# Three parity banks for keys and values in place of four, in a hybrid attention and state-space layer

**Profile.** How to read it: one execution, slowest core, us unless ns; L and a number is a source line. 1 busy time by engine, 2 the same in 40 slices (tenths; PEclk the granted TensorE clock), 3 DMA queues, 4 the chain that set the end, 5 groups by cost and what they waited for, 6 DMA issues and landing times.

```text
span 853.7 us, 12957 instructions; the slowest of 8 cores (845.3 to 853.7 us)
## 1 busy us (share of the span) xinstructions
PE 806.0 (94%) x5231; PEld 730.8 (86%) x5231; DVE 405.9 (48%) x682; ACT 359.5 (42%) x724; POOL 191.3 (22%) x143
## 2 busy tenths in 40 slices
PE   2789989999999999999999999999999999999797
PEld 2567788888888888889998999999899999989585
DVE  4586586565657557655341423324142322414554
ACT  5555543536445356355241423324142332423442
POOL 3673031312303203213322112222211222220000
PEclk9999999999999999999999999999999999999899
DMA  8430020110101101103311011212101121210871
GB/s 226 148 121 4 23 71 7 50 29 22 50 22 28 51 1 50 50 1 108 99 51 50 26 31 51 56 50 56 51 25 32 49 58 50 56 53 5 269 266 49
DMA packets 63826, 53.33 MB, mean 62 GB/s; under 512 B 4348, under 2 KB 57784, under 8 KB 63384
## 3 DMA queue, kind: packets, MB, share of 16 engines
q1 hardware_dynamic: 63288, 50.54, 20.2%
q0 software_dynamic: 480, 1.97, 0.6%
HBM read 49.48 MB, written 3.01 MB: 61 GB/s over the span
## 4 chain that ended last, share of the span: by engine, by line
PE 85%; DVE 4%; POOL 3%; SPq 2%; ACT 2%; DMA 1%; issue 1%; DVEq 0%; POOLq 0%; ACTq 0%
PE ps L1564 19%; PE ps L1566 19%; PE ps L1565 19%; PE ps L1743 3%; PE ps L1603 3%; PE ps L1675 2%; PE ps L1586 2%; POOL w_lo L744 2%; PE ps L1761 2%; DVE conv_out L857 2%; PE ps L1717 2%; PE ps L1835 2%; PE ps L1837 2%; PE ps L1836 2%; PE ps L1714 1%; PE ps L1716 1%
## 5 line engine op out<-in xcount | busy, mean ns | idle before, releaser
L1564 PE MATMUL ps<-u_hi,w_hi 128*128 128x256 f32 (+4 forms) x1056 | 362.1, 343 | 10.7 <-POOL w_lo L744 10.7
L1566 PE MATMUL ps<-u_hi,w_lo 128*128 128x256 f32 (+4 forms) x1056 | 351.8, 333 | 0.0
L1565 PE MATMUL ps<-u_lo,w_hi 128*128 128x256 f32 (+4 forms) x1056 | 351.2, 333 | 0.0
L744 POOL TENSOR_TENSOR w_lo<-w_raw,w_hi 128x1024 fp32r<-128x1024 f32 x50 | 122.8, 2456 | 527.3 <-ACT w_hi L1216 527.3
L1564 PEld LDWEIGHTS ps<-u_hi,w_hi 128*128 128x128 f32 x1056 | 200.1, 190 | 23.6 <-issue 12.3
L1566 PEld LDWEIGHTS ps<-u_hi,w_lo 128*128 128x128 f32 x1056 | 199.8, 189 | 13.2
L1565 PEld LDWEIGHTS ps<-u_lo,w_hi 128*128 128x128 f32 x1056 | 200.3, 190 | 10.9
L857 DVE SCALAR_TENSOR_TENSOR conv_out<-conv_in,taps,conv_out 128x512 f32<-128x512 f32 (+1 forms) x132 | 121.5, 920 | 14.5 <-ACT conv_out L1257 11.2
L1269 ACT ACTIVATE tanh<-conv_out 128x512 f32<-128x512 f32 (+1 forms) x44 | 26.4, 601 | 102.4 <-DVE conv_out L857 102.3
L1110 DVE TENSOR_TENSOR keys_lo<-ps,keys_hi 128x352 fp32r<-128x352 f32 (+4 forms) x40 | 16.7, 435 | 109.1 <-ACT keys_hi L1386 109.1
L1386 ACT ACTIVATE keys_hi<-ps 128x352 fp32r<-128x352 f32 (+4 forms) x40 | 15.0, 395 | 116.4 <-PE ps L1566 116.4
(11 more groups left out here) (204 smaller groups left out, 1056.8 us busy)
## 6 DMA issues: line engine op xcount, KB each, us to landing
w_raw<-in_w_in SPq DMA_DIRECT2D x52, 512.0 KB, 3.8
wo_raw<-in_w_out SPq DMA_DIRECT2D x16, 512.0 KB, 17.1
x_tok<-in_x SPq DMA_DIRECT2D x14, 512.0 KB, 8.1
x_tok_last<-in_x SPq DMA_DIRECT2D x2, 512.0 KB, 7.4
front_masks<-in_masks SPq DMA_DIRECT2D x1, 1024.0 KB, 4.7
y_d<-y POOLq DMA_DIRECT2D x1, 1024.0 KB, 4.4
y_tok<-y_d SPq DMA_DIRECT2D x1, 1024.0 KB, 12.1
x_res<-in_x SPq DMA_DIRECT2D x1, 1024.0 KB, 19.6
```

The lines of the kernel that those rows point to most:

```text
L744: pool.tensor_tensor(w_lo[t % LOW_RING][:, :, :], w_raw[t % LOW_RING][:, :, :], w_hi[t % HIGH_RING][:, :, :].bitcast(F32), ALU.subtract).t ...
L1564: pe.matmul(dst, hi[:, kk, :], u_of[kk], start=(kk == 0), stop=False)
L1565: pe.matmul(dst, hi[:, kk, :], u_of[KT + kk], start=False, stop=False)
L1566: last = pe.matmul(dst, lo[:, kk, :], u_of[kk], start=False, stop=(kk == KT - 1))
```

**Starting point.**

| what | value |
|---|---|
| median of 3 runs | 855.74 us (855.47 to 875.56) |
| profiled execution, its own time | 855.47 us |
| its span on the slowest core (core 7) | 853.7 us (the 8 cores: 845.3 to 853.7) |
| PE, PEld busy | 94%, 86% of the span |
| DVE, ACT, POOL busy | 48%, 42%, 22% |
| mean busy share of the DMA engines by queue | 20.2% (SP's queue), 0.6% (POOL's) |
| chain that ended last | 85% PE, 4% DVE, 3% POOL |

**Reference program.**

```
u    = rms_norm(hid, norm_pre_w)
proj = u @ w_in                        # q, k, v, g, z, x/B/C, dt side by side
q, k, v: 16 heads of 64
attn = sum over (window, dilation) in ((128,1), (512,4), (2048,16)) of
       softmax weights of the pattern * windowed attention of the pattern
attn = attn * silu(g)
y    = state-space scan of x, B, C, dt, gated by z, group-normalised
out  = hid + rms_norm(concat(attn, y) @ w_out, norm_post_w)
```

**Change tried.** The 1344 slots of keys and values that a core needs are cut into three banks of one parity each: 512 odd slots from 1, 512 odd slots from 1025 (the last 192 middle slots and the 320 odd near ones), 320 even slots from 1408. Values move to `v_far` (inside `v_near`), `v_middle` and `v_near`, where each near bank is written to every second column; near keys are written to every second column of their tiles. A pair has 8 blocks. PE's, ACT's and DVE's orders change with it: `weigh` stands behind all k blocks; the far values are turned behind the first scores; half of the gate block stands ahead of the fourth scores; the last values are turned at the end of the pair; DVE makes a class's mask ahead of the class before's front copy, and scales behind that; ACT exponentiates class 3 ahead of the back copy of class 2. In the first pair, DVE's `low_q` goes ahead of what follows at its block, POOL's clearing of rooms one block earlier, and the scan's last leftovers run at a v block.

```diff
+NEAR = (SLOTS - NEAR_START) // 2
+KEY_BANKS = ((1, 2, BANK), (2 * BANK + 1, 2, BANK), (NEAR_START, 2, NEAR))
+V_TILES, V_FIRST = (4, 2, 2, 3), (None, 2, 6, 8)
 # Plan
         for j in range(PAIRS):
+            for tb in range(KB_):
+                pair_block("k", j, tb)
                 if j and tb == 0:
                     turn_p(j - 1, 3)
+            if j:
+                step("weigh", j - 1)
             pair_block("q", j)
+            pair_block("v", j, 0)
+            step("score", j, 0)
+            step("turn_v", j, 0)
+            pair_block("v", j, 1)
+            step("score", j, 1)
+            turn_p(j, 0)
+            pair_block("v", j, 2)
+            step("turn_v", j, 1)
+            step("score", j, 2)
+            turn_p(j, 1)
+            step("part", n, 0)
+            step("part", n, 1)
+            step("turn_v", j, 2)
+            step("score", j, 3)
+            step("part", n, 2)
+            step("part", n, 3)
+            turn_p(j, 2)
+            step("turn_v", j, 3)
 # key_moves
+            near = room[:, NEAR_TILE:, :].rearrange("p t (m e) -> p (t m) e", e=2)
             if tb == 0:
+                return [(far_tiles(room), bank.rearrange("p (m a b) -> p a b m", a=2, b=2))]
             if tb == 1:
+                return [(room[:, 2:4, 0:MIDDLE], bank[:, 0:2 * MIDDLE].rearrange("p (m c) -> p c m", c=2)),
+                        (near[:, :, 1], bank[:, 2 * MIDDLE:])]
+            return [(near[:, :, 0], bank[:, 0:NEAR])]
 # DVE
                     for a in range(CLASSES):
+                        masking(j, a)
                         if a:
                             take_front(j, a - 1)
-                        masking(j, a)
+                        scaling(j, a)
 # take_v (ACT)
+                        ins_ = act.activation(v_far, seen, ACT.Copy)
+                    elif tb == 1:
+                        wait_turn(act, ("turn_v", j, 0))
+                        act.activation(v_middle[:, 0:2 * MIDDLE], seen[:, 0:2 * MIDDLE], ACT.Copy)
+                        ins_ = act.activation(near[:, :, 1], seen[:, 2 * MIDDLE:], ACT.Copy)
+                    else:
+                        ins_ = act.activation(near[:, :, 0], seen, ACT.Copy)
 # ACT, behind take_q
+                    exponentiate(j, 0)
+                    keep_v(j, 0)
+                    take_v(j, 1)
+                    keep_back_p(j, 0)
+                    exponentiate(j, 1)
+                    take_v(j, 2)
+                    keep_v(j, 1)
+                    keep_back_p(j, 1)
+                    exponentiate(j, 2)
+                    keep_v(j, 2)
+                    exponentiate(j, 3)
+                    keep_back_p(j, 2)
+                    keep_v(j, 3)
                     take_g(j)
```

More of the change, by code:

```diff
@@ L96, in banks_of @@
 def banks_of(kind):
-    return TB if kind in "bxkv" else 2 if kind == "c" else 1
+    return TB if kind in "bx" else KB_ if kind in "kv" else 2 if kind == "c" else 1
 class Block:
@@ L113, in __init__ @@
             self.first, self.step, self.width = PRE + 1, 2, LOC
-        assert self.first % 2 == self.step - 1
+        assert self.step == 2 or self.first % 2 == 0
         self.bank, self.use = n % PROJ_RING, n // PROJ_RING
@@ L296, in __init__ @@
         for j in range(PAIRS):
-            for tb in range(TB):
+            for tb in range(KB_):
+                pair_block("k", j, tb)
                 if j and tb == 0:
-                    n = PAIR_BLOCK["k", j, 0].n
-                    step("block", n)
                     turn_p(j - 1, 3)
[L302 to L305, removed]
+            if j:
+                step("weigh", j - 1)
             pair_block("q", j)
[L307 to L322, removed]
+            pair_block("v", j, 0)
[8 more added lines that the diff above has]
+            turn_p(j, 1)
+            n = PAIR_BLOCK["g", j, 0].n
+            step("part", n, 0)
[6 more added lines that the diff above has]
+            step("turn_v", j, 3)
         turn_p(PAIRS - 1, 3)
@@ L431, in build @@
         back_mask = h("back_mask", [P, BACK_MASK])
-        v_own = h("v_own", [P, (CLASSES + 2) * P])
+        v_near = h("v_near", [P, 2 * NEAR])
+        v_far = v_near[:, 0:BANK]
         q_hi = h("q_hi", [P, CLASSES, P], F32R)
@@ L1137, in _ @@
                         take_front(j - 1, 3)
-                        for tb in range(1, TB):
+                        for tb in range(1, KB_):
                             low_k(j, tb)
-                            if tb == 2:
-                                gating(j - 1)
+                        gating(j - 1)
                         low_q(j)
                     for a in range(CLASSES):
+                        masking(j, a)
                         if a:
                             take_front(j, a - 1)
-                        masking(j, a)
+                        scaling(j, a)
                     make_gate(j)
@@ L1347, in take_block @@
                         take_k(b.i, b.tb)
+                    elif b.kind == "v":
+                        take_v(b.i, b.tb)
                     else:
@@ L1408, in take_v @@
                     act.wait_ge(multiplied, b.n + 1)
+                    seen = proj[b.bank][:, 0:b.width]
+                    near = pairs(v_near[:, :])
                     if tb == 0:
@@ L1414, in take_v @@
                             rows_turned(act)
[L1415 to L1420, removed]
-                    else:
-                        room, seen = pairs(v_near[:, 0:b.width]), in_order(proj[b.bank][:, 0:b.width])
-                    act.activation(room, seen, ACT.Copy).then_inc(proj_read[b.bank], 1)
+                        ins_ = act.activation(v_far, seen, ACT.Copy)
[3 more added lines that the diff above has]
+                        ins_ = act.activation(near[:, :, 1], seen[:, 2 * MIDDLE:], ACT.Copy)
+                    else:
+                        ins_ = act.activation(near[:, :, 0], seen, ACT.Copy)
+                    ins_.then_inc(proj_read[b.bank], 1)
                     if b.is_last:
@@ L1435, in keep_v @@
                     else:
-                        dst = v_tok[:, 2:4, :] if part == 1 else near_tiles(v_tok, part)
+                        dst = v_tok[:, V_FIRST[part]:V_FIRST[part] + V_TILES[part], :]
                     act.activation(dst, seen, ACT.Copy).then_inc(turn_read[RING.bank(key)], 1)
@@ L1488, in _ @@
                         behind(PAIR_BLOCK["q", j, 0].n)
+                        behind(PAIR_BLOCK["v", j, 0].n)
                     else:
                         take_q(j)
[L1491 to L1499, removed]
+                        take_v(j, 0)
+                    exponentiate(j, 0)
[11 more added lines that the diff above has]
+                    keep_v(j, 3)
                     take_g(j)
@@ L1721, in turn_v @@
                     _, j, part = key
-                    for tb in (0, 1) if part < 2 else (part,):
-                        wait_taken(pe, PAIR_BLOCK["v", j, tb])
+                    wait_taken(pe, PAIR_BLOCK["v", j, min(part, 2)])
                     if (j, part) == (0, 1):
```

47 lines of the change are left out of this document (20 added, 27 removed).

**Outcome.** Change in run time: -1.1%.

The changed kernel takes **846.62 us** (median), the kernel before 855.61 us beside it: a ratio of **0.989, 95% interval 0.987 to 0.991**. That is faster by 9 us, less than the 2% that a measurement of this kernel is sure to tell from no change. The prediction was 844.3 us (836.5 to 852.0). The ratio leaves out one slow execution of each kernel (865.17 and 875.56 us).

The account below looks back on a forecast made before the run. PE, busy 94% of the span, bounds the kernel, so only its own stream or its waits count. Pair 0 -1.0, six middle pairs -1.17 each, last pair and end -3.2: -11.2 us from 855.5 gives 844.3 us, range 836.5 to 852.

Parts of the forecast that it names:

- Blocks: A pair's k and v blocks and wide projections: fewer, wider matmuls over the same columns, 29.28 against 30.26 us, -0.98 us.
- the blocks give nothing: Rival for the k and v blocks: matmuls cost by the column, 320 as much as 352; about 854 us; 10%.
- `weigh` as cover: Behind all k blocks, `weigh` and q cover the v weights' chain, so PE's wait for `w_lo` goes: -1.26 us a pair.
- The new wait: At the last value transposes PE waits for ACT's back copy of class 2, behind class 3's exponential: about 1.07 us.
- no wait: Rival at the last value transposes: ACT is through with class 3 in time, 7.5 us more gained, 836.8 us; 10%.
- Other waits at nothing: Far values, projection banks and masks cost nothing; ACT's weight rounding ahead of class 1's front transposes adds 0.1 us at most.
- Writes to every second column: Near key and value copies: at most 0.2 to 0.3 us a copy, taken as 0, with 2.4 us kept for the range.
- Pair 0: The first pair, without `weigh`: the scan's last diagonal products cover the chain with q; bounds 0 and -1.17, taken as -1.0 us.
- The clock rival: At each pair's end, waits between transposes lower PE's granted clock: 2.9 us each, 20 us in all, 864.5 us; 8%.
- The end: Last pair, fourth scores to output projection: 7.37 instead of 9.90 us, transposes beside the load; with the pair's rest, -3.2 us.

Follow-up runs that it names:

- e1_weigh_early: The changed kernel with `weigh` put back behind the second k block, all else as changed; 855.07 us, ratio 1.000 to the kernel before.
- e2_weigh_late_only: The kernel before with only `weigh` moved behind all four k blocks (and DVE's `gating` behind all `low_k`); 845.96 us, ratio 0.989.
- e5_two_behind: The changed kernel with the last value transposes behind the next pair's first k block and class 3's transposes behind its second; 837.85 us, ratio 0.981.
- e7_best: e5_two_behind with ACT's rounding of the next k weights moved behind its copy of the second value transposes; 836.58 us, ratio 0.979 to the kernel before.
- e8_dve_old: The changed kernel with DVE's earlier order, the front copy of the class before ahead of the masking; 889.78 us, ratio 1.041 to the kernel before.
- e4_turn_late: The changed kernel with the last value transposes and ACT's copy of them behind the next pair's first k block; 843.25 us, ratio 0.986.

**Why the prediction held, and where it did not.**

Point by point, for a middle pair:

- **Blocks.** -0.98 predicted, -0.89 measured: 512 columns 5.47 to 5.57 us where the earlier trace rows had 5.44, 320 columns 3.61 where 3.52 was taken. The starts behind other work add 0.57 us to the six blocks; 0.48 was reckoned. The rival "the blocks give nothing" is out: 320 columns are not the price of 352.
- **`weigh` as cover.** -1.26 predicted, -1.25 measured, and e1_weigh_early and e2_weigh_late_only show that this term carries the gain.
- **The new wait.** 1.07 us predicted from the earlier trace rows, 1.12 measured (0.88 of it as idle time). The rival "no wait" was wrong for this kernel, but its price was right: with the wait gone and the same blocks, e5_two_behind takes 837.85 us, where 836.8 stood.
- **Other waits at nothing: this step missed.** "I add 0.1", and the sum then took nothing of it; class 1's transposes last 0.92 us, 0.24 over the earlier trace rows. The cause is the one named (ACT's rounding of the next k weights ahead of its value copy), as e7_best shows by moving it: 0.69.
- **Writes to every second column**: taken at nothing. DVE pays nothing, ACT some 20 to 30 ns a copy (last section), off the path but for the copy of the third v block, which stands ahead of the one that class 1's transposes wait for.
- So this pair gained 0.97, not 1.17 us. Pair 0 gained 0.88 (49.24 against 50.12) where 1.0 was taken; what the edits made for the first pair alone are worth, no run shows.
- **The clock rival** is out: the clock is 1.00 at the pair ends. e8_dve_old shows it as a real mechanism of this kernel, though: its 2.5 us a pair end is near the 2.9 of the prediction, once PE stands still for 3.68 instead of 0.88 us.
- **The end: right in size, wrong in its reason, so the size was in part luck.** 7.37 us from the fourth scores to the output projection were predicted, 7.56 measured (779.17 to 786.73). But the prediction let these hang on the last gate matmul and SP's load, with the transposes "beside it". The chain that the trace of after follows there (start, length, what) goes through ACT and DVE instead:

```profile
781.90 0.38 ACT probs_t L1452
...
782.42 0.53 PE ps L1743 x3
...
783.75 0.95 ACT wo_hi L1519
...
784.72 1.22 DVE wo_lo L1156
785.94 0.66 DVE mix_lo L1166
```

The last value transposes wait for the same back copy, ACT copies them and makes the gate ahead of `wo_hi`, DVE's `wo_lo` stands ahead of `mix_lo`. The load is close behind: ACT had finished `mix_hi` at 785.87, 0.07 us before DVE was free. On the 8 cores this stretch, from the last gate matmul, is now 6.1 us within 0.1. Before, it was 5.95 on the slowest core but 4.3 to 4.4 on four others (core 3: 786.03 to 790.41). So, from the fourth scores on, the slowest core gained 2.3 us here and those four only about 0.7: the term was sized on the core that had the most to gain.

Sum: the span fell by 9.5 us where 11.2 were reckoned. The six middle pairs gave 6.1 for 7.0 (from the first k block of pair 1 to that of pair 7 it was 442.17 to 740.59, 49.74 a pair, and is 441.90 to 734.22, 48.72 a pair), pair 0 gave 0.9 for 1.0, the last pair and the end 3.1 for 3.2. The other 0.6 were lost ahead of pair 0, which begins at 392.66 where it began at 392.05. That is no cost of the change that anything shows: these are two different cores, and over the 8 cores pair 0 begins from 387.95 to 392.05 us before and from 387.22 to 392.66 after. The mechanisms that carry the sum are those of the trace; the term for class 1's transposes and the reason given for the end are not.

**What to carry to other kernels.**

Ask first of a change with many parts which one moves work over the wait that the trace shows: here two moved steps (`weigh`, `gating`) gave all the gain, and the new tiling paid for the wait that its own order made. Where two operations share a pair of banks, write down for every engine what stands ahead of the read that gives the bank back; swapping two steps of ACT was worth 0.64 us a pair, and a block of other work between two users of a bank 0.69 (e4_turn_late's pair of 48.31 us to e5_two_behind's 47.62). And a stall has a second price when it grows: here 0.9 us of it cost a pair 0.9, and 3.7 us cost it the clock as well.

**What the runs showed of the hardware.**

**Where the columns start.** In the kernel before, 24 matmuls of 352 columns take 3.84 us from column 1024 on and 3.98 from column 1376 on: 160 and 166 ns per matmul. Cut at 1408, 320 columns take 3.52 us, 147 ns per matmul, and inside the changed kernel's blocks of 320 columns from 704 on the matmuls follow each other at the same pace (3.61 us with the start behind other work). 1376 is the only one of these starts that is no multiple of 64; whether that is the rule was not tried, and start and width were moved together.

**Writes to every second column cost DVE nothing and ACT little here.** Groups of the changed kernel from 442 to 784 us (busy, mean ns): ACT's two copies of 320 values to every second column, DVE's subtraction of 320 keys likewise, DVE's write to every fourth column and in order:

```profile
L1109 DVE TENSOR_TENSOR keys_lo<-ps,keys_hi 128x320 fp32r<-128x320 f32 x14 | 6.9, 495 | 17.8 <-ACT keys_hi L1388 17.8
...
L1094 DVE SCALAR_TENSOR_TENSOR gate<-ps,gate 128x256 f32<-128x256 f32 x7 | 4.5, 641 | 15.7 <-PE ps L1775 15.7
...
L1101 DVE SCALAR_TENSOR_TENSOR gate<-gate,ps 128x256 f32<-128x256 f32 x8 | 3.4, 422 | 5.7 <-ACT gate L1460 5.7
L1425 ACT ACTIVATE v_near<-ps 128x320 f32<-128x320 f32 x7 | 3.2, 461 | 12.3 <-PE ps L1575 12.3
L1423 ACT ACTIVATE v_near<-ps 128x320 f32<-128x320 f32 x7 | 3.2, 458 | 0.0
```

DVE's same subtraction, written in order, takes 424 ns for 256 and 558 for 384 columns in the kernel before (its reads from PSUM are in another order there), so some 491 for 320; it takes 495 with every second. Its write to every fourth column takes 641 for 256, against 422 in order. ACT takes 378 ns for 256 values in order and 486 for 384, so some 432 for 320; its 458 and 461 are 26 to 29 ns more (20 more by the 466 that 352 in order took in the kernel before). The Trainium skill, "Advanced Engine Details and Errata", section Memory Cachelines, asks for two hits in a 16-byte line of SBUF, which every second float32 gives and every fourth does not; DVE's rows agree with it, and ACT's do to within those 20 to 29 ns.
